# The last of the six modulation sections: products in the projection stage, or VectorE sums of 128 columns during the gate and up products

### Which function is being tuned?

```python
def block(x, mod, ...):
    sh1, sc1, g1, sh2, sc2, g2 = jnp.split(mod, 6, axis=-1)
    h = x * (1 + sc1) + sh1
    m, s_f, s_b = mixer(h, ...)                    # products with w_in, gated linear attention, pooling, w_out
    x = layer_norm(ALPHA * x + g1 * m, ln1_g, ln1_b)
    h = x * (1 + sc2) + sh2
    gate, up = jnp.split(h @ w_gu, 2, axis=-1)     # w_gu: 2048 x 11264
    f = (jax.nn.silu(gate) * up) @ w_down          # w_down: 5632 x 2048
    x = layer_norm(ALPHA * x + g2 * f, ln2_g, ln2_b)
    return x, s_f, s_b

# 128 prompt tokens take c_ctx, 512 sample tokens take c; w_ada: 2048 x 12288, all float32
mod_ctx = jax.nn.silu(c_ctx) @ w_ada + b_ada
mod_lat = (jax.nn.silu(c) @ w_ada + b_ada)[:, None, :]
```

### Which lines change?

The last section leaves the `w_in` stage; the other 48 steps are spread over two of every three of its slots. The section is computed from product 26 on in 16 chunks of 128 columns. In each of 16 steps of a chunk, one after every DVE step of the product loop, DVE adds a 128 x 128 tile of `w_ada`, scaled by the conditioning value of each partition, to two accumulators. Each tile is a load of 64 KB on the same queue as the quads, and there are two buffers for them. In a 17th step ACT and DVE split the two accumulators in high and low parts, and TensorE sums over the partitions with four products of 128 x 2 by 128 x 128, which it issues before the product that follows. ACT copies the row out, and a DMA stores it.

```diff
+def late_at(n):
+    q, k = divmod(n - LATE_FROM, KT + 1)
+    return (q, k) if n >= LATE_FROM and q < N_LATE else (N_LATE, 0)
...
-ADA = [(2, "row", 0), (4, "col", SC), (3, "col", SH), (5, "row", 1)]
+ADA = [(2, "row", 0), (4, "col", SC), (3, "col", SH)]
+LATE, LATE_FROM, LATE_W = 5, 26, 128
+N_LATE = D // LATE_W
...
-N_ADA = 16
+N_ADA = 12
...
-    out, done, behind = [], 0, []
+    out, done, behind, seen = [], 0, [], 0
     for item in flat:
         if item not in (SLOT, INNER):
             out.append(item)
             continue
         last = None
-        if done < ADA_STEPS:
+        seen += item[1] == 0
+        if done < ADA_STEPS and (item == INNER or seen % 3):
             out += [("ada", done // 4, done % 4), ("ada", done // 4, done % 4 + 1)]
             done += 2
...
+    cond_now = vec(V_COND, 32).rearrange("p (k c) -> p k c", c=2)
+    late_acc = [C_COND + LATE_W * c for c in range(2)]
+    late_hi = [C_VEC, C_MOD]
+    late_row = cols(C_VEC, LATE_W)[0:2]
+    def late_stage(i):
+        return cols(C_COND + LATE_W * (2 + i % 2), LATE_W)
...
-                sp.wait_ge(row_out, 16 * 8)
+                sp.wait_ge(row_out, 16 * 4)
...
                 sp.wait_ge(prod_done, N_PROD)
                 sp.wait_ge(xn_out, 16 * TT)
+                sp.wait_ge(late_out, 16 * N_LATE)
...
+        def late_traffic(n):
+            q, k = late_at(n + 2)
+            if q < N_LATE and k < KT:
+                load_late(KT * q + k)
+            q, k = late_at(n - 3)
+            if q < N_LATE and k == KT:
+                sp.wait_ge(late_row_done, q + 1)
+                sp.dma_start(mod_d[1, :, LATE_W * q:LATE_W * q + LATE_W], late_row).then_inc(late_out, 16)
+        def load_late(i):
+            if i < 2:
+                sp.wait_ge(ln1_moments, TT)
+            else:
+                sp.wait_ge(late_used, i - 1)
+            at = LATE * D + LATE_W * (i // KT)
+            sp.dma_start(late_stage(i), w_ada[P * (i % KT):P * (i % KT) + P, at:at + LATE_W]).then_inc(late_in[i % 2], 16)
         for b in range(PLAIN + 1, FB):
+            n = ITEMS + 7 * (b - PLAIN)
             load_quad(b + 1, A12)
+            late_traffic(n - 4)
             load_quad(b + 1, A11)
+            late_traffic(n - 3)
             if b == PLAIN + 1:
                 store_hid(0)
             store_hid(b - 2)
             load_quad(b + 1, A21)
+            late_traffic(n - 2)
             load_quad(b + 1, A22)
+            for i in range(-1, 3):
+                late_traffic(n + i)
...
+        def late_act(n):
+            q, k = late_at(n)
+            if q < N_LATE and k == KT:
+                act.wait_ge(late_used, KT * (q + 1))
+                if q:
+                    act.wait_ge(late_out, 16 * q)
+                for c in range(2):
+                    ins = nc.scalar.activation(perm_r[:, late_hi[c]:late_hi[c] + LATE_W], cols(late_acc[c], LATE_W),
+                                               ACT.Copy)
+                ins.then_inc(late_rounded, 1)
+            q, k = late_at(n - 2)
+            if q < N_LATE and k == KT:
+                act.wait_ge(late_sum, q + 1)
+                nc.scalar.activation(late_row, ps[0:2, (n + 4) % 8, HALF:HALF + LATE_W],
+                                     ACT.Copy).then_inc(late_row_done, 1)
         for n in range(9, N_PROD):
             b, i = prod_of(n)
             if n > N_PLAIN and i == 1:
                 act.wait_ge(prod_done, n)
                 act.wait_ge(gated, 2 * b - 2)
                 nc.scalar.activation(post_a(b), prod_bank(n - 1), ACT.Copy).then_inc(first_copy, 1)
+            late_act(n)
             if n - 1 < N_ITEM:
                 prod_round(n - 1)
...
+        def late_step(n):
+            q, k = late_at(n)
+            if q == N_LATE:
+                return
+            if k == KT:
+                dve.wait_ge(late_rounded, q + 1)
+                for c in range(2):
+                    acc, hi = slice(late_acc[c], late_acc[c] + LATE_W), slice(late_hi[c], late_hi[c] + LATE_W)
+                    ins = nc.vector.tensor_tensor(perm_r[:, acc], perm[:, acc], perm_r[:, hi].bitcast(F32),
+                                                  ALU.subtract)
+                ins.then_inc(late_residue, 1)
+                return
+            i = KT * q + k
+            dve.wait_ge(late_in[i % 2], 16 * (i // 2 + 1))
+            if k:
+                dve.wait_ge(late_used, i)
+            else:
+                dve.wait_ge(cond_ready, 2)
+                if q:
+                    dve.wait_ge(late_sum, q)
+            for c in range(2):
+                acc, by = cols(late_acc[c], LATE_W), cond_now[:, k, c:c + 1]
+                if k:
+                    ins = nc.vector.scalar_tensor_tensor(acc, late_stage(i), by, acc, ALU.mult, ALU.add)
+                else:
+                    ins = nc.vector.tensor_scalar(acc, late_stage(i), by, None, ALU.mult)
+            ins.then_inc(late_used, 1)
...
                 post(n - 1)
             if n - 1 < N_ITEM:
                 prod_rest(n - 1)
+            late_step(n)
...
+        def sum_late(n):
+            q, k = late_at(n - 1)
+            if q == N_LATE or k < KT:
+                return
+            pe.wait_ge(sel_ready, 1)
+            pe.wait_ge(late_residue, q + 1)
+            if q:
+                pe.wait_ge(late_row_done, q)
+            out = ps[0:2, (n + 5) % 8, HALF:HALF + LATE_W]
+            for c in range(2):
+                sel = perm_r[:, C_SEL + 2 * c:C_SEL + 2 * c + 2]
+                for part in (late_hi[c], late_acc[c]):
+                    ins = mm(out, sel, perm_r[:, part:part + LATE_W], start=c == 0 and part == late_hi[0],
+                             stop=c == 1 and part == late_acc[1])
+            ins.then_inc(late_sum, 1)
         for n in range(N_PLAIN, N_PROD):
+            sum_late(n)
             pe.wait_ge(prod_split, n - 3)
             bank_free(n)
             product(prod_bank(n), n - 4, prod_of(n)[1], n, True, True)
...
```

More of the change, by code:

```diff
@@ L92 @@
 C_COND = C_SUM + 2
-N_PERM = C_COND + 32 * KT
+C_SEL = C_COND + 32 * KT
+N_PERM = C_SEL + 4
 L_Q, L_K, L_V, L_LA, L_E, L_E3 = 0, 640, 1280, 2560, 3200, 3840
@@ L334, in backbone @@
     w_down_v = w_down.rearrange("(g k p) (nb c) -> nb g p k c", g=N_DG, k=DG, p=P, nb=4)
-    perm = nc.alloc_sbuf_tensor("perm", [P, N_PERM], F32)
+    with nc.sbuf_tensor("perm", [P, N_PERM], F32) as perm:
+        pass
+    perm_r = nc.alloc_sbuf_tensor("perm_r", [P, N_PERM], F32R)
     with nc.sbuf_tensor("x_raw", [P, 2 * KT * T], F32) as x_raw:
@@ L608, in backbone @@
     down_gates = sem("down_gates")
+    sel_ready = sem("sel_ready")
+    late_in = [sem("late_in0"), sem("late_in1")]
+    late_used = sem("late_used")
+    late_rounded = sem("late_rounded")
+    late_residue = sem("late_residue")
+    late_sum = sem("late_sum")
+    late_row_done = sem("late_row_done")
+    late_out = sem("late_out")
     down_filled = sem("down_filled")
@@ L982, in _ @@
                              ACT.Silu).then_inc(cond_ready, 1)
+        act.wait_ge(cond_ready, 1)
+        nc.scalar.activation(vec(V_COND, 32), vec(V_COND, 32), ACT.Silu).then_inc(cond_ready, 1)
+        nc.scalar.activation(perm_r[:, C_SEL:C_SEL + 4], cols(C_IND, 4), ACT.Copy).then_inc(sel_ready, 1)
         def in_rooted(t):
```

### What did one profiled run look like?

How to read it: one execution, slowest core, us unless ns; L and a number is a source line. 1 busy time by engine, 2 the same in 40 slices (tenths; PEclk the granted TensorE clock), 3 DMA queues, 4 the chain that set the end, 5 groups by cost and what they waited for, 6 DMA issues and landing times.

```text
span 2720.1 us, 37395 instructions
## 1 busy us (share of the span) xinstructions
PE 2643.3 (97%) x16040; PEld 2354.7 (87%) x16040; DVE 1424.9 (52%) x1680; ACT 898.4 (33%) x940; POOL 652.8 (24%) x218
## 2 busy tenths in 40 slices
PE   5999999998999999999999999999999999999997
PEld 3787877797988879999999999999999888888875
DVE  5323232346576457655555545555566354444578
ACT  4333333332311154333333333333333333333343
POOL 0000000000000001344443444344434333333440
PEclk9999999999999989999999999999999999999998
DMA  9775757422463142332233323332334645464566
GB/s 378 281 277 209 272 207 255 153 90 91 176 218 118 64 159 80 108 108 88 93 108 108 96 86 106 108 103 84 101 108 158 239 174 213 174 213 166 208 231 233
DMA packets 179384, 438.11 MB, mean 161 GB/s; under 512 B 9980, under 2 KB 25732, under 8 KB 173076
## 3 DMA queue, kind: packets, MB, share of 16 engines
q1 hardware_dynamic: 176916, 430.48, 45.4%
q10 hardware_dynamic: 2304, 5.24, 0.5%
HBM read 401.83 MB, written 33.85 MB: 160 GB/s over the span
## 4 chain that ended last, share of the span: by engine, by line
PE 62%; DVE 11%; DMA 10%; POOL 10%; issue 4%; ACT 3%; SPq 0%; POOLq 0%; ACTq 0%; DVEq 0%
PE ps L2355 6%; PE ps L2356 6%; PE ps L2357 6%; DMA raw_w<-w_gu_b 5%; PE ps L2278 5%; PE ps L2280 5%; PE ps L2279 5%; PE ps L2031 5%; PE ps L2033 5%; PE ps L2032 5%; POOL raw_w L945 3%; PE ps L2011 3%; DVE w_lo L1666 3%; POOL low L942 2%; POOL raw_w L948 2%
## 5 line engine op out<-in xcount | busy, mean ns | idle before, releaser
L1666 DVE TENSOR_TENSOR w_lo<-raw_w,w_hi 128x1024 fp32r<-128x1024 f32 x264 | 336.6, 1276 | 297.6 <-ACT w_hi L1210 294.7
L1210 ACT ACTIVATE w_hi<-raw_w 128x1024 fp32r<-128x1024 f32 x264 | 270.1, 1054 | 601.0 <-POOL raw_w L951 368.9
L2278 PE MATMUL ps<-x_hi,w_hi 128*128 128x320 f32 x1408 | 435.7, 309 | 1.0 <-DVE w_lo L1666 0.7
L2279 PE MATMUL ps<-x_lo,w_hi 128*128 128x320 f32 x1408 | 435.1, 309 | 0.0
L2280 PE MATMUL ps<-x_hi,w_lo 128*128 128x320 f32 x1408 | 435.1, 309 | 0.0
L942 POOL TENSOR_TENSOR low<-raw_w 128x1024 f32<-128x1024 f32 x41 | 103.7, 2528 | 1098.8 <-DMA raw_w<-w_gu_b 1058.7
L1801 DVE TENSOR_TENSOR x_lo<-low,x_hi 128x2560 fp32r<-128x2560 f32 (+2 forms) x55 | 221.3, 4027 | 262.6 <-ACT x_hi L1303 262.6
L2355 PE MATMUL ps<-w_hi,x_hi 128*128 128x512 f32 x880 | 343.8, 391 | 7.7 <-DVE w_lo L1932 2.8
L2356 PE MATMUL ps<-w_lo,x_hi 128*128 128x512 f32 x880 | 343.1, 390 | 0.0
L2357 PE MATMUL ps<-w_hi,x_lo 128*128 128x512 f32 x880 | 342.9, 390 | 0.0
L2278 PE MATMUL ps<-low_r,w_hi 128*128 128x320 f32 x1072 | 333.0, 311 | 1.5 <-DVE w_lo L1666 1.5
(11 more groups left out here) (238 smaller groups left out, 4362.9 us busy)
## 6 DMA issues: line engine op xcount, KB each, us to landing
raw_w<-w_gu_b SPq DMA_DIRECT2D x180, 512.0 KB, 5.6
low<-w_ada SPq DMA_DIRECT2D x68, 1024.0 KB, 6.9
raw_w<-w_down SPq DMA_DIRECT2D x55, 1024.0 KB, 5.2
low<-hidden_scratch SPq DMA_DIRECT2D x33, 1280.0 KB, 6.0
raw_w<-w_in_b SPq DMA_DIRECT2D x33, 1024.0 KB, 9.1
x_raw<-w_ada SPq DMA_DIRECT2D x25, 1024.0 KB, 15.2
raw_w<-w_out SPq DMA_DIRECT2D x16, 1024.0 KB, 5.1
hidden_scratch<-high SPq DMA_DIRECT2D x44, 320.0 KB, 5.9
```

The lines of the kernel that those rows point to most:

```text
L1210: nc.scalar.activation(weight(0, w), src, ACT.Copy).then_inc(prod_hi, 1)
L1666: nc.vector.tensor_tensor(weight(1, n), src, weight(0, n).bitcast(F32), ALU.subtract).then_inc(prod_split, 1)
L2278: mm(out, wh, version(v, 0, k), start=first and k == 0, stop=False)
L2279: mm(out, wh, version(v, 1, k), start=False, stop=False)
```

### How fast was the old version?

| what | value |
|---|---|
| time, median of 3 runs | 2715.37 us (2713.58 to 2716.63) |
| profiled execution | 2721.88 us, span 2720.1 us |
| PE busy over the span | 2643.3 us (97%) |
| the 64 `ada` steps of the `w_in` stage | 512 PE records of line 2011, in 120 to 517 us, 61.6 us busy |
| 1450 to 2100 us, inside gate and up | PE 648.12 of 650 us, DVE 354.60, ACT 225.51, POOL 281.64, DMA share 0.32 |
| granted TensorE clock | 0.991 of full speed over the span |

### Did it help?

The edit cost 3.7% of the run time.

The changed kernel takes 2819.64 us (median of five runs, 2813.08 to 2823.79) against 2716.63 us for the kernel before on the same chip: ratio 1.0371, 95% interval 1.036 to 1.0382. It is slower by 3.7%, some 103 us, and lies 10 us above the range of the prediction.

A forecast was written before the change was run, and what follows sets the result against it. TensorE was taken to bound both stages. The terms -20 (projection), +20 (weight chain), +45 (waits at chunk ends) and +8 (small products) gave +53 us, less overlap +40: 2755 us, range 2700 to 2810.

The forecast's parts named there:

- The direction: Whole kernel: slower by over 0.2%, given a chance of 0.78.
- both places of loss: Gate and up: stalls from VectorE's longer chain, some 20 us, and TensorE's waits at chunk ends, about 45 us.
- The gain of the projection stage: Projection stage: removing eight modulation pairs and four row sums from TensorE saves, with switches, about 20 us.
- The weight loop: Gate and up: three added VectorE steps lengthen each turn 2 to 3 us; stalls in 39 blocks, some 20 us.
- The hand-over: Gate and up, chunk ends: TensorE waits for VectorE's 17th step before the next product; 16 chunks, about 45 us.
- +8 us for the products: Gate and up, chunk ends: TensorE's four small products add about 0.5 us a chunk, 8 us.
- Less some overlap of the stalls: Gate and up: the stalls partly coincide, lowering the summed loss from +53 to +40 us.
- The other side: Gate and up: VectorE catches up, TensorE never waits, leaving 2703 us; faster by over 0.2% had chance 0.16.

### Why was the prediction wrong?

The direction was right and both places of loss were named; the size was not: 2755 us was forecast with 2700 to 2810, 2819.6 measured, a loss of 103 us instead of 40. The main cause of the measured time is that VectorE, given the sums of the last modulation section, falls behind TensorE in gate and up, which becomes 117.8 us longer. With TensorE's small products (four for each chunk of 128 columns, which sum VectorE's accumulators over the partitions) and their wait taken out, 67.4 us of that stay; with all but one tile of each chunk taken out and the wait kept, 51.7 us stay. Their sum, 119.1 us, is the whole.

- **The gain of the projection stage, -20 us: right in kind, a little high.** The stages ahead of gate and up end 16.1 us earlier (13.8 and 2.3).
- **The weight loop, "2 to 3 us more per turn", up to 1 us of stall in 39 blocks, +20 us: the step that failed.** The loop runs from VectorE's split of the item that POOL's last sum feeds, over three further splits, the load of a quad and POOL's four sums, to that split again; the change puts three steps of two additions each among the splits. That item was indeed some 1.5 us early in the block that was read. But 2 to 3 us less 1.5 us are 0.5 to 1.5 us of stall, 20 to 59 us in 39 blocks, and the sum took the least of these. Beyond that the turn itself was mis-sized: a step was priced at 0.5 us from an operation that reads one input from PSUM. Additions with two inputs from SBUF take 0.61 us a step with POOL idle and 2.77 us against one of its sums; by the mean of 664 ns an operation in the changed kernel, a step is 1.3 us. And the wait for tiles was counted once in passing; VectorE waited 69 us for them between 1100 and 2100 us with the small products taken out. There a block came every 26.3 us instead of 24.6, and the term measured 67.4 us. Of these, 36.6 go when the tile loads are taken out as well; if the additions are made reductions with one input from SBUF instead, 15.8 go. The remaining 15, not isolated, are left to the steps' own time and other collisions; the two parts were taken out one at a time, so that they add up is not shown. The Trainium skill, SBUF — State Buffer, section "Who interferes with whom", says that a VectorE instruction with two SBUF inputs contends with a GpSimd instruction that reads SBUF. The traces agree: 71 of 240 steps of additions took 2.7 to 2.8 us and ended within 0.5 us after one of POOL's sums, the others 0.61 us, and a reduction with one SBUF input in place of each addition takes 0.47 us a step under POOL's sums as outside them.
- **The hand-over (TensorE must have VectorE's residue ahead of the very next product), +45 us and +8 us for the products: right in size, partly by luck.** Without the other tiles it costs 51.7 us. The reason given, that VectorE is late while it waits for POOL when TensorE wants the residue, holds for the longest waits. Its distribution did not: waits of 5 to 6 us were expected at three of the seven places in a block where a chunk can end and 1 to 3 us at two; measured were 5.6 us at one, 1.5 to 2.9 us at four and none at two, 33.9 us in all instead of 45. The small products took some 6 us. The rest, some 11 us, fits what the prediction left out, TensorE's lower clock after a wait: in the changed kernel it ran at 1.2 GHz for about 5 us after a wait of 8.3 us, and the lower clock accounts for about 25 us there.
- **"Less some overlap of the stalls", -13 us: wrong.** There was none; the two costs add up to the whole within 1.3 us. TensorE's waits for weights do shrink, from 50.7 us with the small products taken out to 4.6 us in the changed kernel, but the waits ahead of the small products grow by about as much, from 33.9 to 81.7 us.
- **The other side, 2703 us, had VectorE catching up within its slack and TensorE never waiting.** It did not: VectorE was busy 82% of gate and up after the change, and TensorE waited 86 us.

### What carries over to other kernels?

Before giving a lightly loaded engine more work, find the loop that it belongs to and compare the loop's period with that of the bounding engine: here an engine that was 56% busy had its item ready only some 1.5 us ahead of the product that needs it, in a block of 24.6 us, since the work in the loop is serial. Price new work by a row with the same operands in the same company, here two SBUF inputs under POOL's sums. And place a product that needs another engine's result as far behind that result as the engine can be late; a wait on the bounding engine can cost its length and the clock after it, here 82 us and some 25 us.

### What did the runs show of the hardware?

Of 16 waits of TensorE in the changed kernel, the twelve of 3.97 us and more were followed by the four small products of a chunk (128 x 2 by 128 x 128) in 0.58 to 0.59 us together, the length at the lower clock, and the four of 3.21 us and less by such in 0.40 to 0.41 us, the length at the full clock. The length of the wait does not settle it alone: with all but one tile of each chunk taken out, they took 0.58 us after one wait of 2.48 us and 0.40 us after two others as long. In the changed kernel, after the wait of 3.21 us the clock fell all the same, a little later: 0.63 of full speed between 1550 and 1553 us. From the page of the changed kernel (loads, KB each, median us from issue to landing):

```profile
raw_w<-w_gu_b SPq DMA_DIRECT2D x180, 512.0 KB, 4.7
perm<-w_ada SPq DMA_DIRECT2D x256, 64.0 KB, 3.4
```

A tile load has an eighth of the bytes of a quad and took 72% of its time to land.
